# Routed experts on pairs of 64-row blocks, two column groups of the array, in plain fp32

## The edit

Blocks have 64 rows. Two neighbouring blocks of the sorted list make a pair, which fills 128 rows. The rows of the first block are the stationary operand of a 128x64 matmul that writes PSUM partitions 0 to 63, and those of the second that of a matmul into partitions 64 to 127, each with its own expert's weights as the moving operand. The fp32r parts are gone: all is plain fp32. Weights are loaded once for each active expert, in order, into five slots of 3 MB (experts 0 and 1 ahead of the routing result); a table that VectorE works out holds for each block its slot and how many experts must be there, and for each expert the pair after which its slot is free. The second block's weights are copied to fixed buffers (ScalarE gate-up, VectorE down), and the engines read slot numbers from the table by register loads in the loop. GpSimd gathers three pairs ahead of the scatter; a scatter now waits for the one before it, into one table of 2 x 512 rows (second blocks in the upper half). The shared expert's weights are loaded earlier, to another place.

```diff
-MAX_BLOCKS = E + (L * TOPK - E) // P
+HB = P // 2
+MAX_BLOCKS = E + (L * TOPK - E) // HB
+SLOTS, SLOT_LEN = 5, 3 * 2 * D
+PRELOADED = 2
...
-        def gate_up_half(pe, u, half):
-            w, last = w_parts[half], KD // 2 - 1
-            for k in range(KD // 2):
-                kk = half * (KD // 2) + k
-                nc.tensor.matmul(bank(u), x_round[:, u, kk, :], w[:, 0, k, :], start=(kk == 0), stop=False)
-                nc.tensor.matmul(bank(u), x_rest[:, u, kk, :], w[:, 0, k, :], start=False, stop=False)
-                mm = nc.tensor.matmul(bank(u), x_round[:, u, kk, :], w[:, 1, k, :], start=False,
-                                      stop=(half == 1 and k == last))
-            mm.then_inc(s_half, 1)
+        def gate_up(pe, u, p, off):
+            for k in range(KD):
+                if k % 4 == 0:
+                    pe.wait_ge(s_bgu, p * 2 + (k // 4 + 1))
+                nc.tensor.matmul(bank(u)[0:HB, :], xgT[:, u, k, 0:HB],
+                                 arena[:, bass.ds(off + (ring_at + k * 2 * DE), 2 * DE)],
+                                 start=(k == 0), stop=(k == KD - 1))
+                mm = nc.tensor.matmul(bank(u)[HB:P, :], xgT[:, u, k, HB:P], gu_b[:, k, :],
+                                      start=(k == 0), stop=(k == KD - 1))
+                if k % 4 == 3:
+                    mm.then_inc(s_half, 1)
...
             for f in range(2):
-                mm = nc.tensor.matmul(bank(5 + half), hhT[:, u, f, :], down_w[:, u, f, half * 512:(half + 1) * 512],
+                at = ring_at + KD * 2 * DE + f * D + half * 512
+                nc.tensor.matmul(bank(5 + half)[0:HB, :], hhT[:, u, f, 0:HB], arena[:, bass.ds(off + at, 512)],
+                                 start=(f == 0), stop=(f == 1))
+                mm = nc.tensor.matmul(bank(5 + half)[HB:P, :], hhT[:, u, f, HB:P], down_b[:, f, cs],
                                       start=(f == 0), stop=(f == 1))
...
+        def copy_gu(off, half):
+            n = KD * DE
+            return nc.scalar.copy(gu_b.rearrange("p k n -> p (k n)")[:, half * n:(half + 1) * n],
+                                  arena[:, bass.ds(off + (ring_at + half * n), n)])
+        def copy_down(off):
+            return V.tensor_copy(down_b.rearrange("p f n -> p (f n)"),
+                                 arena[:, bass.ds(off + (ring_at + KD * 2 * DE), 2 * D)])
... (SyncE)
+            def load_when_free(slot, a):
+                free = nc.sync.value_load(table[0:1, bass.ds(a + (3 * P - SLOTS), 1)], ...)
+                e = expert_at(a)
+                sp.wait_ge(s_bdn, free)
+                load_expert(slot, e)
... (GpSimd)
+                        pool.wait_ge(s_xt, i * 2 + u + 2)
+                        gather_rows(1 - u).then_inc(s_xg[1 - u], 16)
+                        pool.wait_ge(s_sca[u], i * 16)
+                        pool.wait_ge(s_sca[1 - u], i * 16 + 16 * u)
                         pool.wait_ge(s_yea, i * 2 + u + 1)
                         pool.wait_ge(s_yeb, i * 2 + u + 1)
                         nc.gpsimd.indirect_dma_start(
-                            out=y_dram[u], ... compute_op=ALU.add).then_inc(s_sca[u], 16)
+                            out=y_dram, ... compute_op=ALU.add).then_inc(s_sca[u], 16)
... (TensorE)
+            with pe.Fori(0, NPAIR_IT // 2) as i:
+                for u in range(2):
+                    q = i * 2 + u
+                    with pe.If(q < pairs_n):
+                        with pe.If(q + 1 < pairs_n):
+                            off = slot_of(q + 1)
+                            ready = nc.tensor.value_load(table[0:1, bass.ds(q * 2 + 2, 1)], min_val=1, max_val=E)
+                            pe.wait_ge(s_xea, q + 2)
+                            pe.wait_ge(s_ready, ready)
+                            gate_up(pe, 1 - u, q + 1, off)
+                        pe.wait_ge(s_h, q + 1)
                         turn_hidden(pe, u)
+                        pe.wait_ge(s_xea, q + 2)
                         pe.wait_ge(s_xg[u], i * 16 + 32)
                         turn_rows(pe, u)
+                        off = slot_of(q)
+                        pe.wait_ge(s_hte, q + 1)
+                        pe.wait_ge(s_bdn, q + 2)
+                        down(pe, u, 0, off)
+                        down(pe, u, 1, off)
```

More of the change, by code:

```diff
@@ L242, in build @@
         sg = r.take(2, DE)
-        r = Region(ring_at)
-        gu_w = r.take(3, KD, 2 * DE)
-        down_w = r.take(3, 2, D)
+        dest_i = r.take(LT_ * TOPK, dtype=I32)
+        pad_tab = r.take(NBLK, 2, dtype=I32)
+        slots = r.take(NBLK, 2, dtype=I32)
+        slot_w = slots.bitcast(F32)
+        tokens = r.take(NBLK, dtype=I32)
+        sum_rows = r.take(NBLK, dtype=I32)
+        half_row = r.take(1, dtype=I32)
+        idx_g = r.take(2, 1, dtype=I32)
+        idx_s = r.take(2, 1, dtype=I32)
+        nstep = r.take(4, dtype=I32, parts=1)
+        table = r.take(4 * P, dtype=I32, parts=1)
+        assert r.at <= arena_len
+        assert ring_at + 3 * SLOT_LEN == phase_at
+        r = Region(ring_at + 2 * SLOT_LEN)
+        shared_gu = r.take(KD, 2 * DE)
+        shared_down = r.take(2, D)
         assert r.at <= phase_at
@@ L275, in build @@
         dest_k = r.take(LT_, TOPK)
[L276 to L286, removed]
+        nblk_i = r.take(E, dtype=I32)
+        active = r.take(E)
+        arank = r.take(E)
+        slot_k = r.take(LT_, TOPK)
+        pair_i = r.take(LT_, TOPK, dtype=I32)
+        pair_f = r.take(LT_, TOPK)
+        ecol = r.take(4)
+        jeff = r.take(2)
+        blocks_i = r.take(2, dtype=I32, parts=1)
+        small_i = r.take(2, dtype=I32)
+        small_f = r.take(2)
         assert r.at <= phase_at + 2 * KD * L, r.at
@@ L289, in build @@
         shg = r.take(2, L)
[L290 to L293, removed]
+        onehot = r.take(LT_, TOPK, E)
+        chosen = r.take(TOPK, E)
+        assert r.at <= phase_at + 2 * SLOT_LEN, r.at
         r = Region(after_x1)
         xg = r.take(2, D)
[L296 to L300, removed]
+        xgT = r.take(2, KD, P)
+        y_sh = h2
+        yo = rows[:, 0:2]
+        gu_b = Region(h2_at).take(KD, 2 * DE)
+        down_b = Region(h2_at + LT_ * D).take(2, D)
+        hh = Region(router_at).take(2, DE)
+        hhT = Region(tri_at).take(2, 2, P)
+        y_all = Region(ring_at).take(LT_, D)
+        y_odd = Region(ring_at + SLOT_LEN).take(LT_, D)
         def rounded(name, at, *shape):
@@ L477, in build @@
         s_xz = sem("rows_cleared")
-        s_gul = [sem(f"gate_up_loaded_{u}") for u in range(2)]
-        s_dnl = [sem(f"down_loaded_{u}") for u in range(2)]
+        s_exp_l = [sem(f"expert_loaded_{u}") for u in range(SLOTS)]
+        s_ready = sem("experts_ready")
+        s_bgu = sem("second_gate_up_copied")
+        s_bdn = sem("second_down_copied")
         s_xg = [sem(f"rows_gathered_{u}") for u in range(2)]
@@ L489, in build @@
         h2_dram = nc.dram_tensor("h2_rows", (L, D), F32, kind="Internal").ap()
-        y_dram = [nc.dram_tensor(f"token_outputs_{u}", (L, D), F32, kind="Internal").ap() for u in range(2)]
+        y_dram = nc.dram_tensor("token_outputs", (2 * L, D), F32, kind="Internal").ap()
         slot_dram = nc.dram_tensor("slot_table", (P * NBLK, 2), I32, kind="Internal").ap()
@@ L1179, in turn_hidden, with down, second_of, copy_rows @@
             mm.then_inc(s_th, 1)
-        def down(pe, u, half):
+        def down(pe, u, half, off):
+            cs = slice(half * 512, (half + 1) * 512)
             for f in range(2):
-                mm = nc.tensor.matmul(bank(5 + half), hhT[:, u, f, :], down_w[:, u, f, half * 512:(half + 1) * 512],
+                at = ring_at + KD * 2 * DE + f * D + half * 512
+                nc.tensor.matmul(bank(5 + half)[0:HB, :], hhT[:, u, f, 0:HB], arena[:, bass.ds(off + at, 512)],
+                                 start=(f == 0), stop=(f == 1))
+                mm = nc.tensor.matmul(bank(5 + half)[HB:P, :], hhT[:, u, f, HB:P], down_b[:, f, cs],
                                       start=(f == 0), stop=(f == 1))
             mm.then_inc(s_ym, 1)
[L1187 to L1192, removed]
+        def second_of(eng, p):
+            off = eng.value_load(table[0:1, bass.ds(p * 2 + (P + 1), 1)], min_val=0, max_val=(SLOTS - 1) * SLOT_LEN)
+            ready = eng.value_load(table[0:1, bass.ds(p * 2 + 1, 1)], min_val=1, max_val=E)
+            return off, ready
+        def copy_gu(off, half):
[5 more added lines that the diff above has]
+                                 arena[:, bass.ds(off + (ring_at + KD * 2 * DE), 2 * D)])
+        def copy_rows(u):
+            return nc.scalar.copy(xgT[:, u], ps[:, 3:5, :].rearrange("p b (k n) -> p (b k) n", k=4))
+        def silu_gate(u):
+            return nc.scalar.activation(sg[:, u, :], bank(u)[:, 0:DE], ACT.Silu)
+        def hidden(u, at, first=False):
+            return V.scalar_tensor_tensor(hh[:, u, :], bank(u)[:, DE:2 * DE], slot_w[:, 0, 1:2] if first else
```

(193 more changed lines are left out.)

171 lines of the change are left out of this document (64 added, 107 removed).

## The computation

```python
SEQ, D_MODEL, N_EXPERTS, TOP_K, D_EXPERT = 512, 1024, 64, 6, 256
idx, w = route(xf, router_w, router_bias)       # 6 of 64 experts for each of 512 tokens
def expert_block(acc, blk):
    tok, wt, e = blk                            # rows of one expert
    y = swiglu(xf[tok], e_gate[e], e_up[e], e_down[e])
    return acc.at[tok].add(y * wt[:, None]), None
# swiglu: (silu(x @ wg) * (x @ wu)) @ wd
return routed + shared                          # shared: one more expert, on all tokens
```

## Where the time went without the edit

| | |
|---|---|
| median of 3 runs | 1809.41 us (1802.28 to 1812.75) |
| the profiled execution | 1811.03 us, span 1809.2 us |
| TensorE matmul busy | 1641.2 us, 91% |
| VectorE / ScalarE / GpSimd busy | 968.8 / 605.1 / 462.4 us |
| mean granted TensorE clock | 0.957 of full speed |
| moved by DMA | 291.14 MB, 161 GB/s over the span |

### Profiler output for the unedited kernel

One profiled execution on the slowest core, in us unless ns is written; L12 is line 12 of the kernel. 1 busy time (PEld: TensorE's weight loads), 2 busy tenths in 40 slices (PEclk: granted clock), 3 DMA queues, 4 the chain that ended last, 5 costly groups with the idle time before them and its releaser, 6 DMA issues.

```text
span 1809.2 us, 20097 instructions
## 1 busy us (share of the span) xinstructions
PE 1641.2 (91%) x6519; PEld 1124.4 (62%) x6519; DVE 968.8 (54%) x1145; ACT 605.1 (33%) x732; POOL 462.4 (26%) x380
## 2 busy tenths in 40 slices
PE   5999899888999999998998985799999999999990
PEld 3556666444445788756887852566767666676660
DVE  1122246833222666436676443567777766767665
ACT  3333122222121112112320210355555545555451
POOL 0000145500011343310003005243343444343433
PEclk9999999898999999999999988799999999999995
DMA  7210102003122000006556203588999988789874
GB/s 311 74 47 32 38 4 90 0 10 130 55 76 76 7 12 12 1 24 244 194 186 251 108 28 142 202 289 277 328 343 326 343 322 286 250 291 332 288 261 147
DMA packets 53481, 291.14 MB, mean 161 GB/s; under 512 B 16730, under 2 KB 19778, under 8 KB 30904
## 3 DMA queue, kind: packets, MB, share of 16 engines
q1 hardware_dynamic: 31240, 257.98, 38.1%
q0 software_dynamic: 19296, 28.28, 6.6%
q10 hardware_dynamic: 2896, 4.20, 0.8%
HBM read 289.53 MB, written 39.96 MB: 182 GB/s over the span
## 4 chain that ended last, share of the span: by engine, by line
PE 41%; DMA 7%; DVE 6%; issue 3%; POOL 2%; ACT 2%; ACTq 0%; DVEq 0%; SPq 0%; POOLq 0%
PE ps L1005 7%; PE ps L1183 7%; DMA arena<-in_w_gu 5%; PE ps L1162 5%; PE ps L1164 5%; PE ps L1163 5%; PE ps L1609 3%; PE ps L1153 2%; PE ps L1008 2%; POOL slot_table L1388 1%; PE ps L1623 1%; PE ps L886 1%; DVE weight_parts_high L1172 1%; DMA arena<-in_w_in 1%; ACT weight_parts_high L1169 1%
## 5 line engine op out<-in xcount | busy, mean ns | idle before, releaser
L561 PE MATMUL ps<-arena 128*128 128x512 f32 (+1 forms) x736 | 294.8, 557 | 1.9 <-ACTq L524 1.9
L561 PEld LDWEIGHTS ps<-arena 128*128 128x128 f32 x736 | 140.1, 194 | 141.3 <-issue 135.6
L1183 PE MATMUL ps<-arena 128*128 128x512 f32 x480 | 215.9, 593 | 0.0
L1172 DVE TENSOR_TENSOR weight_parts_low<-arena,weight_parts_low 128x2048 fp32r<-128x2048 f32 x62 | 142.1, 2292 | 116.4 <-ACT weight_parts_low L1169 116.4
L1169 ACT CAST weight_parts_low<-arena 128x2048 fp32r<-128x2048 f32 x62 | 118.3, 1908 | 256.4 <-DMA arena<-in_w_gu 123.6
L1172 DVE TENSOR_TENSOR weight_parts_high<-arena,weight_parts_high 128x2048 fp32r<-128x2048 f32 x62 | 142.0, 2290 | 22.9 <-ACT weight_parts_high L1169 22.4
L633 DVE SCALAR_TENSOR_TENSOR arena<-ps,arena 128x511 f32<-128x511 f32 (+1 forms) x46 | 31.8, 691 | 220.2 <-ACT arena L605 220.2
L1435 POOL DMA_INDIRECT token_outputs<-arena x60 | 95.8, 1596 | 194.1 <-DVE arena L2119 183.6
L1183 PEld LDWEIGHTS ps<-arena 128*128 128x128 f32 x480 | 86.5, 190 | 86.1 <-issue 86.1
L886 PE MATMUL ps<-arena 128*128 128x256 f32 x512 | 119.9, 394 | 9.1 <-DVE arena L923 9.1
L1162 PE MATMUL ps<-weight_parts_low,rows_rounded 128*128 128x512 f32 x244 | 115.5, 473 | 9.3 <-DVE rows_rest L1191 7.6
(11 more groups left out here) (292 smaller groups left out, 2855.3 us busy)
## 6 DMA issues: line engine op xcount, KB each, us to landing
arena<-in_w_gu SPq DMA_DIRECT2D x53, 2048.0 KB, 11.1
arena<-in_w_down SPq DMA_DIRECT2D x52, 1024.0 KB, 7.0
arena<-in_w_in SPq DMA_DIRECT2D x30, 1024.0 KB, 4.8
arena<-in_ada SPq DMA_DIRECT2D x24, 1024.0 KB, 4.8
arena<-in_w_hy_out SPq DMA_DIRECT2D x4, 1024.0 KB, 4.8
arena<-in_w_ssm_out SPq DMA_DIRECT2D x4, 1024.0 KB, 4.7
arena<-in_w_o SPq DMA_DIRECT2D x4, 1024.0 KB, 5.9
arena<-token_outputs SPq DMA_DIRECT2D x8, 512.0 KB, 6.9
```

What stands on the lines that cost most here:

```text
L561: mm = nc.tensor.matmul(bank(g % 4)[:, 0:n], ring[:, item % RING, k, c * P:(c + 1) * P], hT[:, k, t0:t0 + n], start=(k == 0), stop=(k == K ...
L1172: return nc.vector.tensor_tensor(w_parts[half][:, 1], gu_w[:, u, half * (KD // 2):(half + 1) * (KD // 2), :], w_parts[half][:, 0].bitcast( ...
L1183: mm = nc.tensor.matmul(bank(5 + half), hhT[:, u, f, :], down_w[:, u, f, half * 512:(half + 1) * 512], start=(f == 0), stop=(f == 1))
```

## On the chip

Run time went up by 8.0%.

The changed kernel takes 1953.77 us against 1809.89 us before, a ratio of 1.0798 (95% interval 1.0781 to 1.0815): 144 us slower. The stretch of the expert loop, from the first turned rows to the last down product, grew from 618 us (1139 to 1757) to 756 us (1143 to 1899). Ahead of the loop 4 us were added and behind it nothing changed, so 138 of the 142 us between the two profiled executions lie in the loop.

What follows compares the result with a forecast made beforehand. TensorE (480 us), chained scatters (470) and weight loads (515) were taken as near limits, none wholly hidden, so 525 us of loop. Saving about 80 us there and some 10 at the start gave 1718 us, range 1650 to 1800.

Steps and rivals of the forecast that it cites:

- bytes over a rate (515 us for the loop): Expert loop: weights of 52 x 3 MB, less five slots filled ahead, with rows about 173 MB, 515 us at 336 GB/s.
- a flat 13.3 us a pair: Expert loop: no limit hides wholly behind the others, register loads and branches come on top; 525 us in all.
- the column groups run at the same time: TensorE in the loop: condition for 12.2 us a pair, with gate-up at 8 x 0.9 us.
- 12.2 us for TensorE's work of a pair: Expert loop: 8 x 0.9 us for gate-up, 3.6 for down and 1.4 for transposes.
- The case that I named as the strongest for a slower kernel: TensorE: column groups do not overlap, 23 us a pair, loop about 910 us, kernel near 2100 us; slower had chance 0.20.
- My chance of 0.20 for slower: Whole kernel: chance of slower, beside 0.77 for faster by over 0.5% and 0.03 for within 0.5%.
- 39 to 40 pairs: Expert loop: 3,072 rows spread unevenly were estimated to make 78 to 80 blocks of 64, two to a pair.
- what I gave for TensorE's work: Expert loop: 480 us in all, at 12.2 us a pair.
- scatters in one chain, near 12 us a pair: Loop scatters follow one another: 10.1 us each to land, with issue and index copy near 12 us, 470 us in all.
- a surcharge for register loads and branches: Expert loop: they come on top of limits that do not wholly hide each other, giving 13.3 us a pair.
- The 10 us that I took off the start: Ahead of the loop: the start without rounding gives some 10 us more of saving.

## Looking back

### Why the prediction was wrong

I forecast 1718 us and a range of 1650 to 1800 us, faster; the kernel took 1953.8 us, slower.

- **Main cause: expert weights that come too late, because five slots with a late release and a held signal leave no lookahead.** A pair uses up to two new experts. The gate-up product of pair q + 2 stands in TensorE's order ahead of the down product of pair q + 1, so where every expert has one block, the weights of pairs q + 1 and q + 2 must both be there, and the second expert of pair q + 2 goes into the slot of the first of pair q. That slot is given back only after the down product of pair q and the copy of the next second down matrix. The load is then issued at the moment it is needed (SyncE waited 400 us for slots in the loop, in 25 waits), and its 9.6 us of landing, ScalarE's weight copy and TensorE's restart at the lower clock stand one behind the other: 33 us a pair for 11.7. With the loads after the fifth and their waits left out, all else unchanged, the kernel took 1685.3 us, 268 us less. One more slot, with the same bytes, brought it from 1953.8 to 1805.8 us, no faster than the 1809.9 us before.
- **The failed step: I priced the weights as bytes over a rate (515 us for the loop) and took the rest of their cost for hidden, with a flat 13.3 us a pair for all that overlaps badly.** The pairs took 18.4 us on average (756 us for 41). The rate was no limit: the loop with five slots moved less (0.61 DMA share, 229 GB/s in the stretch where the kernel before had 0.93 and 336), and loads of one eighth of the bytes still took 1902.4 us. I never followed one slot from its last reader through its release and its load to its next reader, though the diff had all of it: the pairs of 33 us are the sum of that ring, and those of 23 us end with a signal held behind it.
- **Missed in the same step: a signal behind a wait.** SyncE says that expert a has landed only after it has found a slot for expert a + 1, so weights that lay ready were not used: for 3 to 16 us in each of eight pairs of 23 us, 86 us together. With short loads, signalling first saved 76 us (1902.4 to 1826.3). With full loads the same reordering cost 16 us (1970.1), since it leaves one load under way at a time, 12 us from issue to issue. So the held signal is a real cost with short loads, what it costs with full ones was not measured by itself, and moving it alone is no cure.
- **Right: the column groups run at the same time.** Two 64-row matmuls start within 0.01 us of each other every 0.43 us, and a pair with its data takes 11.7 us; I had 12.2 us for TensorE's work of a pair. With the later loads left out the loop takes 487 us where the one before took 618. The case that I named as the strongest for a slower kernel, groups that do not overlap and 2100 us, is not what made it slower. My chance of 0.20 for slower went to the wrong mechanism.
- **Right, nearly: the number of pairs.** I had 39 to 40 pairs, from the loads and blocks of before; there are 41. At 11.7 us that is 480 us, what I gave for TensorE's work.
- **Not a limit: the scatters, register loads and copies.** I feared scatters in one chain, near 12 us a pair, and a surcharge for register loads and branches. A scatter landed in 6.4 us (median) in the changed kernel where it had needed 10.1 us before, and without the late weights the loop ran at 11.7 us a pair with TensorE busy for 200 of 200 us, and all of these were in it. What I took for about 1 us a pair was next to nil, and what I took for nil was 6.5 us a pair (268 us over 41). The 10 us that I took off the start did not show either: the first rows were turned 4 us later than before.
- **The clock went with the idle time.** It is 0.77 of full speed in the starved stretch and 1.00 in the same stretch of the loop without further loads. TensorE's first steps after a wait take 0.84 us in place of 0.42, about 3 us in a 33 us pair. It stays at 1.00 once the later loads and their waits are left out, so I read it as a consequence of the waits and no cause of its own.

With loads cut to an eighth, the 268 us read as 51 us for transfer, 76 us for the held signal and 141 us that remain; 111 of these lie in eight pairs that wait for a slot freed late and for the short landing behind it. The first two figures are good to some 7 us, as the kernel before took 1816.7 us beside the short loads and 1810.0 us beside the short loads with the signal first. This is one order of taking the parts away; they overlap, and with full loads the slot and the transfer act together, as the 148 us of a sixth slot show. No kernel had both a signal free of the wait for a slot and two full loads under way, so the cure is argued and not shown. A release of the gate-up part of a slot right after its product, ahead of the down part, wasn't tried.

### What to carry to other kernels

When weights go through a ring of slots, count lookahead in what one step of the consumer holds: how many slots are still unread when the next step's load must already be issued, and add landing, copies and signal. A ring that has enough bandwidth can still starve the consumer, and its sign in this profile is a DMA share that falls (0.61 for 0.93) while the loader waits for the consumer (400 us for slots, 148 us for landings). Don't put the signal that something has landed behind a wait for space in the same queue, but don't cure it by letting only one load be under way either; the Trainium skill, in "DMA: Bandwidth & Descriptors", section "Rules for kernel authors", asks for early issue and a late wait, and the traces here agree: issue at the moment of need cost 33 us a pair where 11.7 us were possible.

### What the runs showed of the hardware

Plain fp32 matmuls with 64 stationary columns in two column groups ran fully side by side, with two weight loads and two matmuls per group for each product, and a full pair every 11.7 us through nearly the whole loop once no weights came late; my chance of one in five for a slower kernel rested on the case that they would not. The second surprise is the load: 3.1 MB from memory, with no other weight load under way, needed about 12 us from issue to issue (the kernel with five slots and the signal first), though slices of 0.75 us showed 350 to 481 GB/s for two thirds of the 9 us in which bytes moved. At 420 GB/s 3.1 MB is 7.5 us, so some 4 us of each such load go to issue, ramp, landing and signal, by this estimate. Two loads issued 3.3 us apart in the changed kernel had both landed 17.5 us after the first issue, so a second load under way covers about 3 us of each.
